# Hand-set feeding points for three norms, and the first mixer's modulation pieces over more points, in a two-layer hybrid decoder step on eight cores

## The chip, the cores and the metric

The kernel runs on the 8 cores of one Trainium2 chip, one prompt sequence and 16 sample sequences on each, with no exchange between cores. The metric is the device time in microseconds of the slowest core. TensorE is the matrix engine (PE in the profile), DVE the vector engine, ACT the scalar engine, POOL is GpSimd, which issues all weight loads here, and SP issues the other transfers.

## The reference, cut to what matters

```
for l in range(DEPTH):                       # DEPTH = 2
    mod = silu(c) @ w_ada[l] + b_ada[l]      # 6 vectors of D = 1024: sh1 sc1 g1 sh2 sc2 g2
    h = rmsnorm(x, norm_mix[l]) * (1 + sc1) + sh1
    if l % 2 == 0:                           # first mixer ("m0")
        a, xin, bg, cg = split(h @ w_in0)
        ya = einsum(trailing_mean(a) - a, w_pool) * s_pool
        yb = bg * causal_dwconv(cg * xin)
        mix = concat(ya, yb) @ w_out0
    else:                                    # gating mixer ("m1")
        u, v = split(gelu(h @ w_uv1))
        mix = (u * spatial_gating(rmsnorm(v))) @ w_out1
    x = x + g1 * mix
    h = rmsnorm(x, norm_ffn[l]) * (1 + sc2) + sh2
    up = causal_dwconv(h @ ffn_up[l])        # "f0", "f1"
    x = x + g2 * (gelu(up_a) * up_b) @ ffn_down[l]
```

## The kernel before, in words

Each core's 2048 prompt positions are two streams of 1024. Stream A has the 128 sample positions with it (st = 0, normalised input in `ha`), stream B has none (st = 1, in `hb`). Channels lie on partitions. The program runs eight stages one after the other, m0A m0B f0A f0B m1A m1B f1A f1B, and each of the five engines has a program of its own that walks the same stages; they meet at semaphores, and each engine works strictly in the order in which its program is written.

During a stage the norm of the *other* stream, which the next stage needs, is made in small steps. A stage calls `feed` a fixed number of times (`NFEED`: 39 in m0A, 33 in m0B, 39 in m1A) at fixed places between its own matmuls, evictions and vector work, on every engine, and a table says which steps each call does:

- `sq`: two rows of squares on ACT (half of them on DVE in m1A and m1B); `sqs`: those of the samples. `sums`: TensorE sums them over the channels (matmuls ps<-ones_bf), DVE reads the result, POOL takes the power -1/2.
- `split`: DVE writes the root as three bf16 parts (spl). `trans`: TensorE transposes them (ps<-ident_bf,spl), ACT copies them out (rstd<-ps). `bcast`: TensorE spreads the root over the partitions (pp<-rstd,sel), `rcopy`: ACT copies that to SBUF (rstd<-pp). The first `ap` on DVE waits for that copy.
- `ap`: DVE makes two rows of x * scale * root (bg<-xb,mod,rstd), and ACT adds the shift to the rows of the *previous* `ap` (hb<-bg,mod). A row on DVE waits until ACT has done the row four before. `aps0`, `aps1`: the same for the samples, on DVE.

The next stage's first matmul waits until all 16 half rows of ha or hb are there. A feeding point can also hold modulation pieces: a piece is one of 24 blocks of w_ada per layer (512 KB), 16 matmuls of 17 columns (ps<-sc_t,wsl), read out by DVE (mod<-ps,par_t).

Weights go through seven slots (`wsl`) in the order in which TensorE uses them; POOL issues a load when the slot's last user is done, at fixed ticks in its program. PSUM has three buffers of two banks (`pp`) and two single banks (`ps`). Each is handed out in turn, in TensorE's order, so the user of a single bank waits until the engine that reads the user *two before* has done so.

m0A has the pool part (P 0 to 3 and the pool maps S2b 0 to 3) and four convs; conv i has the blocks x, c and b, each 8 sample matmuls (ps<-ha,wsl), two halves of 8 matmuls of 512 columns (pp<-ha,wsl), a feeding point behind each half. ACT evicts x and b; DVE multiplies c by x (E<-pp,E), ACT then starts the taps (`yinit`, Y<-E,par_t), DVE does two more (Y<-E,par_t,Y) and `conv_end` makes R<-R,Y. Behind conv 0 and conv 1 come pool maps 2 and 3. m0A's feeding points 11 to 16 lie in conv 0, 18 to 23 in conv 1, 25 to 30 in conv 2 and 32 to 37 in conv 3; m0B's 5 to 10, 12 to 17, 19 to 24, 26 to 31. In m1A the points 12 to 38 lie three to a head: u (two halves), the gating matmuls z of the head before, the sample blocks. m0A's and m0B's tables came from a list of steps spread evenly over the calls; those of the other stages are set by number (`norm_at`). In DVE the table's points in a conv are: one, conv_end of the conv before, one, product of the samples, one, product of c, two, the two taps, one. In ACT: sample eviction of x, one, eviction of x, two, tap start (conv 0 has it behind b), one, sample eviction of b, one, eviction of b, one.

Of the kernel before, what the change touches and what calls it, by code (L numbers as in the profile page):

```python
# [33 lines left out]

SQ_STEPS = [("sq", ti, k) for ti in range(2) for k in range(0, 8, 2)]
AP_STEPS = [("ap", ti, k) for ti in range(2) for k in range(0, 10, 2)]
STEPS_A = SQ_STEPS + ["sqs", None, None, "sums", None, "split", "trans", None, "bcast", "rcopy", None, "aps0", "aps1"] + AP_STEPS
STEPS_B = SQ_STEPS + [None, None, "sums", None, "split", "trans", None, "bcast", "rcopy", None] + AP_STEPS
FIN_STEPS = [("fin", ti, k) for ti in range(2) for k in range(0, 8, 2)]
NORM_STEPS = {"m0A": [None] * 16 + STEPS_B, "m0B": STEPS_A}  # L40
NFEED = {"m0A": 39, "m0B": 33, "f0A": 42, "f0B": 42, "m1A": 39, "m1B": 37, "f1A": 42, "f1B": 36}


def norm_at(squares, chain, products, last=()):

    return list(zip(squares, SQ_STEPS)) + [(p, x) for x, p in chain.items()] + list(zip(products, AP_STEPS)) + list(last)
# [2 lines left out]
FFN_CHAIN = {"sums": 12, "split": 13, "trans": 14, "bcast": 16, "rcopy": 17}  # L49
FFN_A = norm_at(range(1, 9), {"sqs": 9, **FFN_CHAIN, "aps0": 18, "aps1": 20}, (24, 25, 27, 28, 30, 31, 33, 34, 36, 37))  # L50
FFN_B = norm_at(range(1, 9), FFN_CHAIN, (18, 20, 24, 25, 27, 28, 30, 31, 33, 34))
NORM_AT = {"f0A": FFN_B, "f0B": FFN_A, "f1A": FFN_B,
           "m1A": norm_at((0, 2, 4, 6, 1, 3, 5, 7), {"sums": 10, "split": 12, "trans": 13, "bcast": 15, "rcopy": 16},
                          (17, 18, 20, 21, 23, 24, 26, 27, 29, 30)),
           "m1B": norm_at((0, 2, 4, 6, 1, 3, 5, 7),
                          {"sqs": 8, "sums": 10, "split": 12, "trans": 13, "bcast": 15, "rcopy": 16, "aps0": 17, "aps1": 18},
                          (19, 20, 22, 23, 25, 26, 28, 29, 31, 32)),
           "f1B": norm_at(range(1, 9), {"sqs": 9, **FFN_CHAIN}, (),
                          list(zip((18, 20, 24, 25, 27, 28, 29, 31), FIN_STEPS)) + [(33, "fins")])}

ADA_AT = {"m0A": (0, 8, (25, 26, 27, 28, 29, 30, 31, 32, 34, 35)), "m0B": (0, 18, (0, 5, 17, 18, 21, 26)),
          "f0A": (1, 0, (1, 2, 3, 4, 8, 13, 17, 21, 22, 23, 29, 40)), "f0B": (1, 12, (2, 4, 9, 16, 21, 23, 32, 40)),
          "m1A": (1, 20, (0, 9, 21, 28))}

# [1 line left out]
def feed_table(s):  # L66

    calls = NFEED[s]
    layer, first, points = ADA_AT.get(s, (0, 0, ()))
    placed = NORM_AT.get(s)  # L70
    if placed is None:
        steps = NORM_STEPS[s]
        upto = [min(len(steps), -(-len(steps) * c * 20 // (17 * calls))) for c in range(calls + 1)]
        placed = [(c, x) for c in range(calls) for x in steps[upto[c]:upto[c + 1]] if x is not None]
    return [([x for p, x in placed if p == c], [(layer, first + i) for i, p in enumerate(points) if p == c])
            for c in range(calls)]


FEED = {s: feed_table(s) for s in STAGES}


# [2443 lines left out]
```

How the kernel before makes its waits and increments, by code:

```python
        def pair(key):  # L713
            n = pl.pr[key]
            if n >= 3:
                e.wait_ge(pp_free[n % 3], n // 3)
            return PP[n % 3], pp_full[n % 3]
# [1 line left out]
        def single(key):  # L720
            n = pl.ps[key]
            if n >= 2:
                e.wait_ge(ps_free[n % 2], n // 2)
            return bank_of(key)[0], ps_full[n % 2]
# [1 line left out]
        def piece(spec):  # L727
            slot, gen = pl.piece[spec]
            e.wait_ge(w_full[slot], 16 * gen)
            return slot
# [10 lines left out]
        def h_ready(s):  # L741
            n = HFROM[s]
            e.wait_ge(ha_made, HA0[n] + 16)
            if NST[n] == 0:
                e.wait_ge(hs_made, HS0[n] + 1)
# [21 lines left out]
        def feed(s, f):  # L768
            steps, pieces = f.next()
            st = NST[s]
            for x in steps:
                if x == "sums":
                    out, full = single(("sums", s))
                    e.wait_ge(sq_made, SQ0[s] + 8)
                    last = sums(out, st, 0)
                    if s in SQ_DVE:
                        e.wait_ge(sqd_made, 8 * SI[s] + 8)
                        if st == 0:
                            e.wait_ge(sq_made, SQ0[s] + 9)
                    else:
                        e.wait_ge(sq_made, SQ0[s] + (17 if st == 0 else 16))
                    last = sums(out, st, 1)
# [3 lines left out]
                elif x == "trans":  # L786
                    out, full = single(("trans", s))
                    e.wait_ge(spl_made, 4 * NI[s] + 4)
                    e.wait_ge(sel_made, 4)
```

## Time and profile before

| | us |
|---|---|
| median of 3 runs | 1502.24 (1500.83 to 1647.15) |
| the profiled execution, its own time | 1500.74 |
| its span, slowest core (core 7) | 1499.2 |
| spans of the other cores | 1495.0 to 1498.5 |

| stretch, us from the span's start | TensorE busy | granted clock | share of the DMA engines |
|---|---|---|---|
| 44 to 145 (m0A) | 79.80 of 101 | 0.88 | 0.84 |
| 176 to 250 (most of m0B) | 68.09 of 74 | 0.95 | 0.63 |
| 250 to 400 (f0A) | 148.18 of 150 | 1.00 | 0.61 |
| 800 to 870 (m1A and the start of m1B) | 67.15 of 70 | 0.98 | 0.61 |

One execution was recorded by the profiler, and times within the kernel are counted from the start of its span. A clock of 1.00 is 2.4 GHz; while it is at its lower level, matmuls take twice as long.

### The profile page before, as it was taken

How to read it: one execution, taken by the hardware profiler on the slowest of the kernel's cores; microseconds unless marked ns; L12 is line 12 of the kernel's file. 1: busy time of each engine (PE TensorE's matmuls, PEld its weight loads, DVE VectorE, ACT ScalarE, POOL GpSimd, SP SyncE). 2: the span in 40 equal slices, each digit the busy share in tenths (PEclk: the TensorE clock that was granted, in tenths of full speed). 3: DMA queues.
4: the chain of work that ended last, by engine and by line, in shares of the span. 5: the costliest groups of instructions: out<-in, count | busy, mean ns of one | idle time of the engine just before them, and what ended most of it. 6: DMA issues, size and time to landing. Idle time of an engine off the chain costs nothing.

```text
span 1499.2 us, 26968 instructions; the slowest of 8 cores (1495.0 to 1499.2 us)
## 1 busy us (share of the span) xinstructions
PE 1413.8 (94%) x9234; PEld 735.5 (49%) x9234; DVE 1049.1 (70%) x1109; ACT 792.7 (53%) x970; POOL 326.3 (22%) x777
## 2 busy tenths in 40 slices
PE   1778989999999999999999999999999999999996
PEld 1334544455555544444457566445555544444444
DVE  1666558667689777769756535667868877767996
ACT  3345046457365555647544515536637663765553
POOL 2212112123132212223113002112213221221220
PEclk9989999999999999999999999999999999999998
DMA  9959658457666544655545733445444444444733
GB/s 210 201 133 149 114 87 133 84 100 130 116 113 105 102 69 77 117 87 94 100 79 81 134 55 62 81 79 100 76 76 87 90 75 75 83 71 95 160 56 113
DMA packets 62251, 151.71 MB, mean 101 GB/s; under 512 B 12962, under 2 KB 27938, under 8 KB 61604
## 3 DMA queue, kind: packets, MB, share of 16 engines
q0 software_dynamic: 33984, 120.34, 48.9%
q1 hardware_dynamic: 28132, 29.64, 6.4%
q8 instruction: 76, 1.25, 0.3%
q14 instruction: 59, 0.48, 0.1%
HBM read 252.42 MB, written 17.85 MB: 180 GB/s over the span
## 4 chain that ended last, share of the span: by engine, by line
PE 78%; DVE 7%; DMA 5%; issue 5%; ACT 4%; POOL 0%; DVEq 0%; ACTq 0%; SPq 0%; POOLq 0%
PE pp L710 71%; PE ps L710 6%; DVE Y L1450 3%; DMA wsl<-w_ada 3%; ACT Y L1116 2%; ACT E L1116 1%; DVE R L1453 1%; DMA xa<-xp 1%; DVE bg L1450 1%; DMA R<-stp 1%; DVE Y L1453 1%; ACT hb L1116 0%; ACT ha L1116 0%; DMA yp<-ha 0%; DVE xb L1450 0%
## 5 line engine op out<-in xcount | busy, mean ns | idle before, releaser
L1450 DVE SCALAR_TENSOR_TENSOR Y<-E,par_t,Y 128x1184 f32<-128x1184 f32 (+1 forms) x368 | 502.2, 1366 | 215.2 <-ACT Y L1116 156.0
L710 PE MATMUL pp<-ha,wsl 128*128 128x512 bf16 (+1 forms) x1840 | 426.7, 383 | 0.3
L710 PE MATMUL pp<-R,wsl 128*128 128x512 bf16 (+2 forms) x1928 | 421.8, 375 | 2.6 <-ACT rstd L1116 2.4
L710 PE MATMUL pp<-hb,wsl 128*128 128x512 bf16 x1792 | 399.7, 381 | 1.5 <-DVE xa L1450 0.8
L1116 ACT ACTIVATE E<-pp 128x1024 f32<-128x1024 f32 x192 | 196.2, 1022 | 307.3 <-PE pp L710 301.2
L710 PEld LDWEIGHTS pp<-R,wsl 128*128 128x128 bf16 x1928 | 185.0, 98 | 215.2 <-issue 4.9
L710 PEld LDWEIGHTS pp<-hb,wsl 128*128 128x128 bf16 x1792 | 174.1, 98 | 211.1 <-issue 8.4
L1116 ACT ACTIVATE Y<-E,par_t 128x1184 f32<-128x1184 f32 (+1 forms) x184 | 240.6, 1307 | 67.8 <-DVE R L1453 25.7
L710 PEld LDWEIGHTS pp<-ha,wsl 128*128 128x128 bf16 x1840 | 176.2, 99 | 191.5 <-issue 11.3
L1962 POOL COPY cffn<-E 128x2 f32<-128x2 f32 x176 | 84.5, 480 | 446.9 <-ACT E L1116 446.9
L1453 DVE TENSOR_TENSOR R<-Y 128x1184 bf16<-128x1184 f32 (+1 forms) x86 | 112.1, 1304 | 5.4 <-ACT Y L1116 5.3
L1116 ACT ACTIVATE Y<-Y 128x1184 f32<-128x1184 f32 (+1 forms) x88 | 97.8, 1111 | 18.0 <-DVE Y L1450 17.8
L1450 DVE SCALAR_TENSOR_TENSOR xa<-pp,mod,xa 128x1024 f32<-128x1024 f32 x64 | 79.8, 1278 | 32.0 <-PE pp L710 32.0
L1450 DVE SCALAR_TENSOR_TENSOR xb<-pp,mod,xb 128x1024 f32<-128x1024 f32 (+3 forms) x80 | 83.2, 1065 | 20.2 <-PE pp L710 20.2
L1116 ACT ACTIVATE Y<-pp 128x1024 f32<-128x1024 f32 x33 | 33.7, 1020 | 99.7 <-PE pp L710 68.3
L1958 POOL DMA_DIRECT2D wsl<-ffn_up x88 | 46.8, 532 | 171.4 <-PE pp L710 114.5
L710 PE MATMUL ps<-ha,wsl 128*128 128x128 bf16 x896 | 69.6, 222 | 5.2 <-ACT ha L1116 2.9
L710 PEld LDWEIGHTS ps<-ha,wsl 128*128 128x128 bf16 x896 | 58.6, 99 | 26.0 <-issue 6.9
L1116 ACT ACTIVATE E<-ps 128x128 f32<-128x128 f32 x92 | 24.4, 266 | 77.4 <-PE ps L710 73.2
L710 PE MATMUL ps<-sc_t,wsl 128*128 128x17 bf16 x768 | 26.9, 172 | 34.3 <-DMA wsl<-w_ada 34.2
L1116 ACT ACTIVATE hb<-xb 128x512 bf16<-128x512 f32 (+2 forms) x80 | 42.7, 577 | 23.1 <-DVE xb L1450 22.9
L1958 POOL DMA_DIRECT2D wsl<-w_ada x48 | 25.9, 541 | 117.0 <-PE pp L710 79.1
(128 smaller groups left out, 987.5 us busy)
## 6 DMA issues: line engine op xcount, KB each, us to landing
wsl<-ffn_up POOLq DMA_DIRECT2D x88, 512.0 KB, 5.7
wsl<-w_ada POOLq DMA_DIRECT2D x48, 512.0 KB, 9.4
wsl<-ffn_down POOLq DMA_DIRECT2D x32, 448.0 KB, 5.1
wsl<-w_in POOLq DMA_DIRECT2D x16, 512.0 KB, 14.8
wsl<-w_out POOLq DMA_DIRECT2D x16, 512.0 KB, 9.1
wsl<-ffn_down POOLq DMA_DIRECT2D x16, 512.0 KB, 5.6
wsl<-w_uv POOLq DMA_DIRECT2D x16, 512.0 KB, 6.6
o_ffn_s<-E SPq DMA_DIRECT2D x88, 80.0 KB, 4.9
```

Source lines behind the costliest of these rows:

```text
L710: last = e.matmul(out, lhsT=l, rhs=r, start=start and i == 0, stop=stop and i == len(terms) - 1)
L1116: return e.activation(out=out, in_=in_, func=func, **kw)
L1450: return e.scalar_tensor_tensor(out=out, in0=in0, scalar=scalar, in1=in1, op0=op0, op1=op1)
L1453: return e.tensor_tensor(out=out, in0=in0, in1=in1, op=op)
L1958: e.dma_start(out=wsl[slot][:, 0:n], in_=src).then_inc(w_full[slot], 16)
L1962: return e.tensor_copy(out=out, in_=in_)
```

## The change

The two lists from which m0A's and m0B's tables were spread are gone, with the code that spread them; both norms get points by number, and the norm of m1A gets new numbers. In m0A squares begin at point 13, and the copy of the spread root (rcopy) moves from point 24 to 28, the last ap from 32 to 37. In m0B the transpose moves from point 12 to 14, and the last ap from 27 to 30. In m1A the transpose moves from 13 to 15 and the last ap from 30 to 32. m0A's ten modulation pieces (8 to 17) move from points 25 to 35 to points 18 to 35. No operation is added or removed.

```diff
-NORM_STEPS = {"m0A": [None] * 16 + STEPS_B, "m0B": STEPS_A}
...
+NORM_AT = {"m0A": norm_at((13, 14, 15, 16, 18, 19, 20, 21), {"sums": 22, "split": 24, "trans": 26, "bcast": 27, "rcopy": 28},
+                          (29, 30, 31, 32, 33, 33, 34, 35, 36, 37)),
+           "m0B": norm_at(range(8), {"sqs": 8, "sums": 9, "split": 12, "trans": 14, "bcast": 16, "rcopy": 17, "aps0": 18, "aps1": 19},
+                          (20, 21, 22, 23, 25, 26, 27, 28, 29, 30)),
+           "f0A": FFN_B, "f0B": FFN_A, "f1A": FFN_B,
+           "m1A": norm_at((0, 2, 4, 6, 1, 3, 5, 7), {"sums": 10, "split": 12, "trans": 15, "bcast": 17, "rcopy": 18},
+                          (19, 20, 21, 23, 24, 26, 27, 29, 30, 32)),
...
-ADA_AT = {"m0A": (0, 8, (25, 26, 27, 28, 29, 30, 31, 32, 34, 35)), "m0B": (0, 18, (0, 5, 17, 18, 21, 26)),
+ADA_AT = {"m0A": (0, 8, (18, 20, 22, 24, 26, 28, 30, 31, 33, 35)), "m0B": (0, 18, (0, 5, 17, 18, 21, 26)),
```

Line numbers of the changed kernel are one lower than those of the kernel before. TensorE in m0A, from the sample block of c of conv 2 to that of x of conv 3, before:

```order
L710 MATMUL ps1<-ha,wsl1 128x128 x8
L710 MATMUL pp2<-ha,wsl1 128x512 x8
L710 MATMUL ps0<-sc_t,wsl5 128x17 x16
L710 MATMUL pp2<-ha,wsl1 128x512 x8
L710 MATMUL ps1<-sc_t,wsl6 128x17 x16
L710 MATMUL ps0<-ha,wsl0 128x128 x8
L710 MATMUL pp0<-ha,wsl0 128x512 x8
L710 MATMUL ps1<-sc_t,wsl3 128x17 x16
L710 MATMUL pp0<-ha,wsl0 128x512 x8
L710 MATMUL ps0<-sc_t,wsl4 128x17 x16
L710 MATMUL ps1<-sc_t,wsl2 128x17 x16
L710 MATMUL ps0<-ha,wsl0 128x128 x8
```

and now:

```order
L709 MATMUL ps0<-ha,wsl2 128x128 x8
L709 MATMUL pp0<-ha,wsl2 128x512 x16
L709 MATMUL ps1<-sc_t,wsl1 128x17 x16
L709 MATMUL ps0<-sc_t,wsl3 128x17 x16
L709 MATMUL ps1<-ha,wsl2 128x128 x8
```

The lower piece begins with the sample block of b of conv 2; pieces 14 and 15 stand behind b's halves, and the sample block of x of conv 3 (the last row) takes bank ps1, which piece 14 had; before, pieces 12 to 14 stood there, and it took ps0, which piece 13 had. DVE at the same place, from the product of c of conv 2, before:

```order
L1453 TENSOR_TENSOR E1<-pp2,E2 128x1024
L1453 TENSOR_TENSOR mod<-ps1,par_t 128x34
L1450 SCALAR_TENSOR_TENSOR bg<-xb,mod,rstd 128x512 x2
L1453 TENSOR_TENSOR mod<-ps1,par_t 128x34
L1450 SCALAR_TENSOR_TENSOR Y1<-E1,par_t,Y1 128x1184 x2
```

and now:

```order
L1452 TENSOR_TENSOR E1<-pp1,E2 128x1024
L1452 TENSOR_TENSOR mod<-ps1,par_t 128x34
L1449 SCALAR_TENSOR_TENSOR bg<-xb,mod,rstd 128x512 x2
L1449 SCALAR_TENSOR_TENSOR Y1<-E1,par_t,Y1 128x1184 x2
L1449 SCALAR_TENSOR_TENSOR bg<-xb,mod,rstd 128x512 x2
L1452 TENSOR_TENSOR mod<-ps1,par_t 128x34
```

The first two rows of products are now the norm's first (before they were its ninth and tenth), and piece 14 is read (the last row) behind two pairs of products and the taps. ACT at the end of m0A, from the eviction of x of conv 3 to the first of m0B (E0<-pp1), before:

```order
L1116 ACTIVATE E2<-pp1 128x1024
L1116 ACTIVATE Y0<-E0,par_t 128x1184
L1116 ACTIVATE R<-ps1 128x128
L1116 ACTIVATE R<-pp0 128x1024
L1116 ACTIVATE E0<-pp1 128x1024
```

and now:

```order
L1115 ACTIVATE E2<-pp1 128x1024
L1115 ACTIVATE hb<-bg,mod 128x512 x4
L1115 ACTIVATE Y0<-E0,par_t 128x1184
L1115 ACTIVATE hb<-bg,mod 128x512 x2
L1115 ACTIVATE R<-ps1 128x128
L1115 ACTIVATE hb<-bg,mod 128x512 x2
L1115 ACTIVATE R<-pp0 128x1024
L1115 ACTIVATE hb<-bg,mod 128x512 x2
L1115 ACTIVATE E0<-pp1 128x1024
```

Ten of the 16 half rows of hb now stand here, six of them behind the tap start of conv 3 (Y0<-E0); before, all 16 stood ahead of these rows.

## Rows read from the trace of the kernel before

**Rows 1.** The page, busy time of each engine, share of the span, instructions.

```profile
PE 1413.8 (94%) x9234; PEld 735.5 (49%) x9234; DVE 1049.1 (70%) x1109; ACT 792.7 (53%) x970; POOL 326.3 (22%) x777
```

**Rows 2.** TensorE's waits, 86 to 148 us: us in total, times, longest.

```profile
PE ps L710 <- ACT R L1116: 5.6, 1, 5.6
PE ps L710 <- DMA wsl<-w_ada: 3.7, 3, 2.8
PE ps L710 <- DVE spl L1453: 2.6, 1, 2.6
PE ps L710 <- ACT hb L1116: 0.9, 1, 0.9
PE ps L710 <- DVE mod L1453: 0.3, 1, 0.3
```

**Rows 3.** Timeline of TensorE in m0A: start, duration, what, [idle before <-releaser].

```profile
87.86 3.62 PE L710 MATMUL pp<-ha,wsl 128*128 128x512 bf16 x16
97.09 0.99 PE L710 MATMUL ps<-ones_bf,hb 128*128 128x1 bf16 x32 [5.62 <-ACT R L1116]
...
100.68 5.31 PE L710 MATMUL pp<-ha,wsl 128*128 128x512 bf16 x16
...
109.23 3.62 PE L710 MATMUL pp<-ha,wsl 128*128 128x512 bf16 x16
...
121.16 1.89 PE L710 MATMUL pp<-ha,wsl 128*128 128x512 bf16 x8
...
148.64 10.52 PE L710 MATMUL pp<-hb,wsl 128*128 128x512 bf16 x48
```

**Rows 4.** The chain that ended last: start, time to the next piece, what.

```profile
252.71 3.45 PE pp L710 x16
...
833.54 0.45 PE ps L710 x8
...
847.74 0.39 PE ps L710 x16
```

**Rows 5.** Timeline of ACT in m0A.

```profile
94.17 1.37 ACT L1116 ACTIVATE Y<-E,par_t 128x1184 f32<-128x1184 f32 x1 [4.17 <-DVE Y L1453]
...
96.49 0.35 ACT L1116 ACTIVATE R<-ps,par_t 128x128 bf16<-128x128 f32 x1
...
107.67 1.37 ACT L1116 ACTIVATE Y<-E,par_t 128x1184 f32<-128x1184 f32 x1 [7.71 <-DVE E L1453]
...
126.17 1.32 ACT L1116 ACTIVATE hb<-bg,mod 128x512 bf16<-128x512 f32 x2
```

**Rows 6.** Timeline of DVE in m0A.

```profile
106.24 1.22 DVE L1453 TENSOR_TENSOR E<-pp,E 128x1024 f32<-128x1024 f32 x1 [4.94 <-PE pp L710]
...
109.15 3.00 DVE L1450 SCALAR_TENSOR_TENSOR Y<-E,par_t,Y 128x1184 f32<-128x1184 f32 x2 [0.77 <-ACT Y L1116]
116.32 1.42 DVE L1450 SCALAR_TENSOR_TENSOR bg<-xb,mod,rstd 128x512 f32<-128x512 f32 x2 [4.17 <-ACT rstd L1116]
```

**Rows 7.** Timeline of TensorE in m0B and at the start of f0A.

```profile
215.72 0.27 PE L710 MATMUL ps<-ident_bf,spl 128*32 128x128 bf16 x1 [5.91 <-DVE spl L1453]
215.92 5.70 PE L710 MATMUL pp<-hb,wsl 128*128 128x512 bf16 x16
...
252.11 0.61 PE L710 MATMUL ps<-ha,wsl 128*128 128x128 bf16 x8 [1.82 <-ACT ha L1116]
```

**Rows 8.** Timeline of ACT in m0B, rcopy.

```profile
226.88 1.00 ACT L1116 ACTIVATE rstd<-pp 128x1024 f32<-128x1024 f32 x1
```

**Rows 9.** Timeline of DVE in m0B, first sample product and four of the norm's.

```profile
229.67 1.22 DVE L1453 TENSOR_TENSOR bg<-xs_t,rstd 128x1024 f32<-128x1024 f32 x1
...
234.06 2.74 DVE L1450 SCALAR_TENSOR_TENSOR bg<-xa,mod,rstd 128x512 f32<-128x512 f32 x4 [0.42 <-issue]
```

**Rows 10.** Timeline of TensorE in m1A.

```profile
821.25 0.27 PE L710 MATMUL ps<-ident_bf,spl 128*32 128x128 bf16 x1 [2.85 <-DVE spl L1453]
...
822.28 2.90 PE L710 MATMUL pp<-ha,wsl 128*128 128x512 bf16 x8
```

More of the change, by code:

```diff
@@ L36 @@
 AP_STEPS = [("ap", ti, k) for ti in range(2) for k in range(0, 10, 2)]
-STEPS_A = SQ_STEPS + ["sqs", None, None, "sums", None, "split", "trans", None, "bcast", "rcopy", None, "aps0", "aps1"] + AP_STEPS
-STEPS_B = SQ_STEPS + [None, None, "sums", None, "split", "trans", None, "bcast", "rcopy", None] + AP_STEPS
 FIN_STEPS = [("fin", ti, k) for ti in range(2) for k in range(0, 8, 2)]
-NORM_STEPS = {"m0A": [None] * 16 + STEPS_B, "m0B": STEPS_A}
 NFEED = {"m0A": 39, "m0B": 33, "f0A": 42, "f0B": 42, "m1A": 39, "m1B": 37, "f1A": 42, "f1B": 36}
@@ L51 @@
 FFN_B = norm_at(range(1, 9), FFN_CHAIN, (18, 20, 24, 25, 27, 28, 30, 31, 33, 34))
-NORM_AT = {"f0A": FFN_B, "f0B": FFN_A, "f1A": FFN_B,
-           "m1A": norm_at((0, 2, 4, 6, 1, 3, 5, 7), {"sums": 10, "split": 12, "trans": 13, "bcast": 15, "rcopy": 16},
-                          (17, 18, 20, 21, 23, 24, 26, 27, 29, 30)),
+NORM_AT = {"m0A": norm_at((13, 14, 15, 16, 18, 19, 20, 21), {"sums": 22, "split": 24, "trans": 26, "bcast": 27, "rcopy": 28},
[5 more added lines that the diff above has]
+                          (19, 20, 21, 23, 24, 26, 27, 29, 30, 32)),
            "m1B": norm_at((0, 2, 4, 6, 1, 3, 5, 7),
@@ L69, in feed_table @@
     layer, first, points = ADA_AT.get(s, (0, 0, ()))
[L70 to L74, printed above, removed]
+    placed = NORM_AT[s]
     return [([x for p, x in placed if p == c], [(layer, first + i) for i, p in enumerate(points) if p == c])
```

## The prediction

> **What bounds the kernel now.** I read the page first. TensorE is busy 94% of the span [rows 1], so an edit of feeding points can win only where TensorE waits, and the low clock behind a wait. Next comes TensorE's list of waits in the stretch that the diff touches most, from the end of the pool part of m0A to its last matmul: five causes, 13.1 us together, of which 5.6 behind an ACT eviction, 3.7 in three waits on w_ada pieces and 2.6 behind the split [rows 2]. Then its timeline gives the places [rows 3]: the 5.62 us end at 97.09 in front of the sums, the 2.6 in front of the transpose of the split, just ahead of the 16 matmuls at 109.23, and m0B begins at 148.64. In m0B one wait of 5.91 stands in front of the transpose, and f0A begins behind one of 1.82 [rows 7]; in m1A it is 2.85 at 821.25 [rows 10]. Read the matmul durations too. The 16 matmuls of a block begin 3.45 apart from the next work at the high clock, 1.73 for a half, 8 sample matmuls take 0.45 and a modulation piece 0.39 [rows 4]. At 100.68 the same 16 show 5.31, at 215.92 5.70, at 109.23 3.62 [rows 3, 7]: after waits of 5.6 and 5.9 the clock was at its lower level (1.2 instead of 2.4 GHz) long enough to cost some 1.7 to 2.1, after one of 2.6 not at all, and after one of 2.85 the half at 822.28 shows 2.90 [rows 10]. Waits on this engine are the whole subject; the work is the same before and after.
>
> **m0A up to the block c of conv 2.** The 5.62 us are not removed. They end when ACT evicts the sample bank of pool map 2 (96.49), and ACT stands in front of that in its conv tap start at 94.17, which waits for DVE's pool difference 3 [rows 5]; none of it moves. Piece 8 now sits between the halves of block x of conv 1 and takes exactly that bank, so TensorE stops one half earlier: x starts at 87.86, the first half is issued by 89.6, and the wait is 7.4 instead of 5.6, with the second half behind it, +1.7. Then:
> - Two more pieces than before stand ahead of c's end (five, not three): 2 x 0.4 = +0.8.
> - Waits: before 0.9 (last squares) and 2.6 (split) [rows 2]. The split now has a whole block more and is in time. But the last squares stand in ACT behind the tap start of conv 1, which follows DVE's product of c 1 (106.24, then 107.67) [rows 5, 6]: the sums wait some 1.4. The sample block x 2 waits 0.9 for the eviction of pool map 3's bank, and the sample block c 2 waits 1.1 for the copy of the transpose, since ACT evicts the whole of x 2 before it. 3.4 against 3.5: -0.1.
> - The clock after the longer wait: +0.1 to +1, near the lower end since the cost of 1.7 was paid before too: +0.1.
>
> Block c of conv 2 ended at 123.05 (121.16 + 1.89) [rows 3]; it ends now some 2.5 later, about 125.5.
>
> **m0A from there to m0B, the core of the sum.** The copy of rstd (rcopy) stood ahead of conv 2 and now stands behind ACT's tap start of conv 2, and that waits for DVE's product of c 2. The first products of the norm (ap) wait for the copy, and the conv taps stand behind them in DVE. From c's end: DVE's product is done at +1.4 (1.22 and 0.2 to start), ACT's tap start at +3.0 (107.67 came 0.2 after the product, and takes 1.37), rcopy at +4.0 (1.00) [rows 5, 6, 8]. DVE then runs two products of the norm (1.4), two taps (3.0) and two products (1.4) [rows 6], and only then reads piece 14 out of its bank: +9.9, TensorE sees it at +10.1. TensorE has b 2 and pieces 13 to 15 to do meanwhile, 3.45 + 0.45 + 3 x 0.4 = 5.1, and then the sample block of x 3 wants the bank of piece 14. **A new wait of 5.0 us**, where before there were the DMA waits. They are gone, since each piece now has the time of several blocks between its slot's release and its use. The bank mechanism is there before, in small: the 0.3 behind DVE mod [rows 2]. Behind it: x 3, piece 16 and c 3 are 8.2, plus 2.1 of clock as after 5.9 us [rows 7], so c 3 ends 20.4 after c 2. Last, m0B needs all 16 half rows of hb. ACT's tap start 3 waits for the product of c 3 (+3.0), and three pairs of hb rows (1.3 each [rows 5]) and b 3's two evictions (0.3 and 1.0, as [rows 5, 8]) stand behind it, because the last ap points moved from 31 and 32 to 36 and 37: +8.2. TensorE would be ready at +4.3. **A second new wait of 3.9.** From c 2's end to m0B's first matmul it is 28.6 now, against 25.6 (148.64 - 123.05). Sum for m0A: +2.5 + 3.0 = +5.5, and 2.1 of clock after the second wait: **+7.6**, from +4 (no clock cost at either place) to +10.
>
> **m0B.** The split is ready where it was, and TensorE sees it at 215.72 [rows 7]; with the transpose two halves later, TensorE does those 3.45 in the wait, and 0.5 more go to squares that end one point later. So block c 1 is done some 6 us earlier. ACT now evicts b 1 before rcopy, which starts at about 222.9, not 226.88 [rows 8]; piece 21 wants the bank that this copy frees and waits 1.7; and the sample products on DVE begin at 224.2, not 229.67 [rows 9]. That 5.5 us lead does not arrive at the end: the last two pairs of ap now come behind the taps' start of conv 3. DVE from 224.2, four products at 2.7 [rows 9]: sample norm 3.8, conv end 1 1.1, eight products with c 2's between 7.0 and 1.0 waiting for ACT, taps 2.6, two products 1.3, conv end 2 1.3, four products 2.7: c 3's product starts at 245.0; it, the tap start and four rows of ha take 1.2 + 0.2 + 1.2 + 2.6, so f0A begins at 250.2, not 252.11 [rows 7]. TensorE is ready at 246.3 (252.11 - 1.82 - 2.08 of clock - 3.45 moved + 1.7 new, within 0.2), and pays 3.9 us of wait; its clock costs 0 (as at 109.23) to 2.1, I take 1.7. The 2.08 that the clock cost at 215.92 is spared, but hidden in the same wait. Sum **-0.2**, from -2.0 to +1.
>
> **m1A.** Sample block u 0 and the first half of u 1 (0.45 + 1.73) now run ahead of the transpose, in the 2.85 that it waited; 0.7 of wait is left and with it goes the low clock (about 1.5: 2.90 against 1.89 for the half, 0.4 for the sample block). rcopy and ap follow two feeds later, and the last rows of hb are still done more than one head ahead of m1B, which alone wants them. **-3.8**, from -2.2 to -4.1.
>
> **Sum.** +7.6 - 0.2 - 3.8 = +3.6 us. The profiled execution took 1500.74 us for a span of 1499.2; it lies 1.5 below the median of 1502.24 of the three runs, so the forecast is 1504.3 by the one and 1505.8 by the other. I take **1505**.
>
> **Where the Trainium skill speaks.** By rows, a wait of 2.6 left the matmuls behind it at the high clock and one of 2.85 did not [rows 3, 10]. TensorE: Matmul & The Clock Gate, section Part 1, says that the low clock is the default and that activity releases it. By that rule each of the three new waits would be followed by the low clock, as in my sum; by the row at 109.23 alone none would, and the sum would be 5.9 lower for it, near 1499.
>
> **Rivals.**
> - Spreading pays. Each stretch has its own scarce resource: weights between 124 and 145, DVE around it. The spread pieces remove 3.7 of DMA wait [rows 2] and the low clock behind it, and if ACT and DVE kept pace (rcopy not held by the tap start), nothing new would wait: -3.7 - 2.1 + 1.7 in m0A, -1.9 in m0B, -3.8 in m1A: -9.8, **1492**. For it: 3.7 us are real. Against: the order of ACT and DVE holds x 3 by construction. The Trainium skill speaks for this rival (Perfetto Trace Analysis, Optimization Strategy): where the busiest engine changes over time, interleaving the regimes may help.
> - Slower, by one mechanism: the low clock is drawn out. If c 1, x 3, m0B's first blocks and f0A's first blocks each cost 3.0, half as much again as the dearest row, rather than 0.1, 2.1, 2.1, 1.7, and m1A keeps its 1.5, the sum is +3.6 + 6.0 + 1.5 = +11: **1513**. For it: the half behind the 2.85 in m1A was slow too [rows 10]. Against: the matmuls at 109.23 were not [rows 3]. It decides once the blocks behind the new waits cost more than 2.3 each: then the sum passes 1506.
> - The change does little: the two new waits (8.9) together shrink to what the DMA waits were (3.7), because DVE and ACT turn out quicker between rows than I chained them, and m1A's gain stands: +3.6 - 5.2 = -1.6, **1500**.
>
> **How the numbers follow.** Forecast 0.5, spreading pays 0.2, drawn-out clock 0.15, little 0.15. The range: 1491 to 1513 takes in the rivals but for the outer half of the two far ones, 0.8. About 2% (30 us) is what a measurement of this kernel can tell from no change; only a tail of each rival passes it: faster 0.02, same 0.96, slower 0.02.
>
> **What would show it.** In the profile of the changed kernel: a wait of about 7.4 on ps<-sc_t by ACT R at 97; one near 5 in front of 8 sample matmuls at 130 to 135, put down to DVE mod; none on w_ada between 95 and 150; one near 4 by ACT hb in front of m0B's first matmul, at about 154; m0B's transpose wait down to 2 to 3; f0A again behind ACT ha, about 4; m1A's split wait under 1. If x 3 does not wait for DVE, the forecast is wrong by 5 us and more, towards the first rival.

## The result, and the profile after

| | before | changed |
|---|---|---|
| median of 9 executions each, us | 1502.44 (1500.28 to 1738.92) | 1519.74 (1506.03 to 1757.8) |
| ratio | | 1.0076 [1.0056, 1.0096] |
| the recorded execution, us | 1500.74 | 1506.03 |
| its span, slowest core, us | 1499.2 (core 7) | 1504.5 (core 4) |

The kernel got slower by less than 2%, and the median of 1519.74 lies above the range of 1491 to 1513. That median is no picture of the change. Three of the changed kernel's nine times (1517.68, 1519.74, 1519.98) are of executions in which two or three pairs of neighbouring cores had a mean granted clock of 0.970 and took some 13 us longer than the rest; none of the seven times of before from 1500.28 to 1502.83 can be such an execution. Three more of the nine (1582.19, 1583.78, 1757.8) had a whole die at a lower clock, and two of before's nine were as long (1647.15, 1738.92); the ratio leaves these five out, and so taken the changed kernel's median is 1512.4, inside the range, so that it needs both kinds of long executions to put the median of nine on 1519.74. Here are two of the changed kernel's nine, and two of the kernel before that came up in later runs (spans of cores 0 to 7 in us, their granted clock below):

```
changed 1519.74   1503.2 1504.6 1504.8 1501.3 1517.7 1517.6 1518.2 1517.4
                  0.983  0.983  0.984  0.984  0.969  0.970  0.969  0.970
changed 1506.92   1504.3 1505.4 1501.8 1502.7 1501.5 1501.6 1504.8 1503.5
                  0.984  0.983  0.985  0.985  0.985  0.986  0.985  0.985
before  1518.41   1499.1 1500.2 1516.9 1515.8 1502.4 1499.2 1501.0 1497.8
                  0.986  0.984  0.969  0.969  0.982  0.986  0.984  0.985
before  1517.25   1515.6 1515.7 1499.8 1500.0 1497.5 1499.5 1499.3 1498.2
                  0.969  0.969  0.984  0.985  0.986  0.985  0.985  0.985
```

The recorded execution has all cores at 0.984 to 0.986, and shows what the change does to the program: +5.3 us. TensorE's waits, 86 to 155 us, to be read beside [rows 2]:

```profile
PE ps L709 <- ACT R L1115: 8.2, 2, 8.0
PE ps L709 <- DVE mod L1452: 4.9, 1, 4.9
PE pp L709 <- ACT hb L1115: 3.8, 1, 3.8
PE ps L709 <- ACT hb L1115: 1.3, 1, 1.3
PE ps L709 <- ACT rstd L1115: 0.8, 1, 0.8
```

The 3.7 us on w_ada and the 2.6 behind the split are gone, and 19.0 us stand where 13.1 stood. The timeline of TensorE in m0A (core 4) has the places, beside [rows 3]:

```profile
94.67 0.58 PE L709 MATMUL ps<-sc_t,wsl 128*128 128x17 bf16 x16 [8.03 <-ACT R L1115]
95.10 3.57 PE L709 MATMUL pp<-ha,wsl 128*128 128x512 bf16 x8
...
107.35 0.94 PE L709 MATMUL ps<-ones_bf,hb 128*128 128x1 bf16 x32 [1.28 <-ACT hb L1115]
108.15 0.55 PE L709 MATMUL ps<-sc_t,wsl 128*128 128x17 bf16 x16
108.77 2.88 PE L709 MATMUL pp<-ha,wsl 128*128 128x512 bf16 x7
...
118.64 0.61 PE L709 MATMUL ps<-ha,wsl 128*128 128x128 bf16 x8 [0.76 <-ACT rstd L1115]
...
123.19 0.55 PE L709 MATMUL ps<-sc_t,wsl 128*128 128x17 bf16 x16
...
133.32 1.01 PE L709 MATMUL ps<-ha,wsl 128*128 128x128 bf16 x8 [4.87 <-DVE mod L1452]
134.55 4.31 PE L709 MATMUL pp<-ha,wsl 128*128 128x512 bf16 x15 [0.22 <-issue]
...
151.26 1.87 PE L709 MATMUL pp<-hb,wsl 128*128 128x512 bf16 x4 [3.78 <-ACT hb L1115]
153.35 11.19 PE L709 MATMUL pp<-hb,wsl 128*128 128x512 bf16 x43 [0.22 <-issue]
```

The first wait ends with piece 8, which is the row with 17 columns; x of conv 3 waits 4.87 for DVE's read of piece 14 (DVE mod), and m0B's first matmul 3.78 for ACT's last rows of hb. Behind each of these waits the matmuls begin at half the clock: eight take 3.57 instead of 1.89, fifteen 4.31 instead of 3.40 (the low clock held for a part of them), and m0B's first 47 take 13.1 where [rows 3] has 48 in 10.52; the mean granted clock from 151.26 to 164.4 is 0.79. Why x 3 waits is in DVE (same core), from the product of c 2 on:

```profile
123.53 1.23 DVE L1452 TENSOR_TENSOR E<-pp,E 128x1024 f32<-128x1024 f32 x1 [3.88 <-PE pp L709]
124.67 0.18 DVE L1452 TENSOR_TENSOR mod<-ps,par_t 128x34 f32<-128x34 f32 x1
127.42 1.41 DVE L1449 SCALAR_TENSOR_TENSOR bg<-xb,mod,rstd 128x512 f32<-128x512 f32 x2 [2.56 <-ACT rstd L1115]
128.75 3.00 DVE L1449 SCALAR_TENSOR_TENSOR Y<-E,par_t,Y 128x1184 f32<-128x1184 f32 x2
131.66 1.41 DVE L1449 SCALAR_TENSOR_TENSOR bg<-xb,mod,rstd 128x512 f32<-128x512 f32 x2
132.99 0.18 DVE L1452 TENSOR_TENSOR mod<-ps,par_t 128x34 f32<-128x34 f32 x1
```

The engine stands idle for 2.56 before the copy of rstd arrives (ACT makes it at 126.24, behind its tap start at 124.96), and the read of piece 14 at 132.99 has two pairs of products and the taps ahead of it. TensorE in m0B and m1A, beside [rows 7, 10]:

```profile
221.09 0.22 PE L709 MATMUL ps<-ident_bf,spl 128*32 128x128 bf16 x1 [2.21 <-DVE spl L1452]
221.24 5.10 PE L709 MATMUL pp<-hb,wsl 128*128 128x512 bf16 x15
...
231.34 0.55 PE L709 MATMUL ps<-sc_t,wsl 128*128 128x17 bf16 x16 [1.51 <-ACT rstd L1115]
...
259.17 0.96 PE L709 MATMUL ps<-ha,wsl 128*128 128x128 bf16 x8 [4.05 <-ACT ha L1115]
259.92 4.99 PE L709 MATMUL pp<-ha,wsl 128*128 128x512 bf16 x15
```

```profile
829.98 0.22 PE L709 MATMUL ps<-ident_bf,spl 128*32 128x128 bf16 x1 [0.67 <-DVE spl L1452]
...
830.64 1.89 PE L709 MATMUL pp<-ha,wsl 128*128 128x512 bf16 x8
```

The transpose's wait in m0B fell from 5.91 to 2.21, but the matmuls behind it are nearly as slow as before, on this core and four others (on the other three, 16 of them take 3.63); f0A waits 4.05 instead of 1.82 and begins at the low clock; in m1A both the wait and the slow half are gone.

### The profile page after: what moved, and what is told of

It is laid out like the page before. It is cut to its first block, busy times and chain, and to the rows that moved or that the text cites. A ratio compares the mean times of both kernels' runs of the same rounds, so it can differ in the third digit from the quotient of the medians.

```text
span 1504.5 us, 26815 instructions; the slowest of 8 cores (1501.5 to 1504.5 us)
## 1 busy us (share of the span) xinstructions
PE 1407.1 (94%) x9081; PEld 735.6 (49%) x9234; DVE 1049.6 (70%) x1109; ACT 792.9 (53%) x970; POOL 324.3 (22%) x777
## 4 chain that ended last, share of the span: by engine, by line
PE 76%; DVE 8%; issue 5%; ACT 5%; DMA 4%; POOL 1%; DVEq 0%; another core or an unknown queue 0%; ACTq 0%; SPq 0%; POOLq 0%
PE pp L709 70%; PE ps L709 6%; DVE Y L1449 3%; ACT Y L1115 2%; DMA wsl<-w_ada 2%; DVE Y L1452 1%; ACT E L1115 1%; DVE R L1452 1%; DVE bg L1449 1%; DMA xa<-xp 1%; DMA R<-stp 1%; DMA yp<-ha 1%; ACT hb L1115 1%; ACT ha L1115 0%; ACT rstd L1115 0%
## 5 line engine op out<-in xcount | busy, mean ns | idle before, releaser
L709 PE MATMUL pp<-R,wsl 128*128 128x512 bf16 (+2 forms) x1881 | 417.5, 374 | 5.1 <-ACT rstd L1115 2.4
L709 PE MATMUL pp<-ha,wsl 128*128 128x512 bf16 (+1 forms) x1777 | 417.7, 383 | 4.4 <-issue 0.6
L709 PE MATMUL ps<-sc_t,wsl 128*128 128x17 bf16 x768 | 26.8, 172 | 38.1 <-DMA wsl<-w_ada 28.4
```

The costliest lines, as they stand in the source:

```text
L709: last = e.matmul(out, lhsT=l, rhs=r, start=start and i == 0, stop=stop and i == len(terms) - 1)
```

## The experiments

Each kernel ran beside the kernel before on the same chip. Since the time of an execution is that of its slowest core, small differences show best in the **spans**: the median over all cores and executions, without the cores that ran at 0.970 or lower, less the same of before in the same group of runs (there 1498.2 to 1498.7).

| kernel | median us | ratio to before | spans, us |
|---|---|---|---|
| again | 1508.72 | 1.0009 [0.9977, 1.0040] | +6.8 |
| again2 | 1508.99 | 1.0034 [1.0009, 1.0060] | +6.7 |
| again3 | 1508.51 | 1.0034 [1.0021, 1.0048] | +6.1 |
| before_same | 1504.34 | 1.0003 [0.9993, 1.0013] | +0.4 |
| m0A_alone | 1508.70 | 1.0026 [0.9986, 1.0067] | +6.4 |
| m0A_undone | 1502.11 | 0.9999 [0.9962, 1.0036] | -0.6 |
| m1A_alone | 1499.77 | 0.9974 [0.9940, 1.0007] | -3.3 |
| m0B_alone | 1505.94 | 1.0015 [0.9992, 1.0039] | +2.9 |
| m0A_pieces | 1502.37 | 0.9994 [0.9983, 1.0006] | +0.9 |
| m0A_piece14 | 1506.73 | 1.0020 [1.0010, 1.0031] | +3.6 |
| m0A_both | 1502.05 | 0.9989 [0.9978, 1.0000] | -1.3 |
| piece8_19 | 1506.84 | 1.0008 [0.9984, 1.0031] | +4.2 |
| m0B_ap27 | 1496.35 | 0.9949 [0.9930, 0.9969] | -6.2 |
| best | 1496.40 | 0.9943 [0.9918, 0.9968] | -8.2 |

**Which times the kernel has, and the three terms.** First the changed kernel again:

> The changed kernel once more. Nine runs of it lay at 1506 to 1507 and at 1518 to 1520; in the upper ones some pairs of neighbouring cores showed a granted clock of 0.970 and spans of 1513 to 1518, the others 0.985 and 1502 to 1504. Theory A (the forecast's sum: waits of 8.0, 1.3, 4.9, 3.8, 2.2, 1.5, 4.1 and 0.7 us) expects 1505 to 1507 in every run. Theory B (a second, larger cost that comes by pairs of cores, on top of the sum) expects runs at 1518 to 1520 here too, and if one is the recorded one, a single long stretch at the low clock in cores of a pair, worth some 13 us.

Measured: 1508.72, a little above Theory A and far from B; 6.8 us in the spans, and none of the ten executions had such a pair of cores. But four of the 31 of before had one (cores 2 and 3). Beside it, one stage's new points at a time (the other tables hold the points of before, as numbers):

```diff
 m0A_alone:  m0A, ADA_AT new;  m0B, m1A as before
 m0A_undone: m0A, ADA_AT as before;  m0B, m1A new
 m1A_alone:  m1A new;  m0A, ADA_AT, m0B as before
 m0B_alone:  m0B new;  m0A, ADA_AT, m1A as before
```

> Only m0A's part of the change: its norm's points and its ten modulation pieces; m0B and m1A as before. By the forecast's terms +7.6 us against the kernel before (the recorded chain gave about +9.6: m0B begins 5.5 later and the clock behind it costs some), so 1508 to 1511, with the waits of 4.9 in front of x of conv 3 and 3.8 in front of m0B. If the larger cost by pairs of cores comes from m0A, it shows here (1520 and more), and not in the kernel with m0A undone.

> The changed kernel with m0A's norm and pieces as before: m0B's and m1A's new points alone. By the forecast's terms -0.2 - 3.8 = -4.0 against the kernel before, so 1497 to 1499; m0B then starts with no wait and f0A with about 4. If the larger cost comes from the low clock at the start of f0A, it shows here with 1510 and more.

> Only m1A's points, the rest as before: the term -3.8 by itself, so 1497 to 1499, the split's wait 0.7 instead of 2.85, and no low clock behind it. A rival: the wait comes back later in the stage or in m1B, then 1501 to 1502.

Measured: m0A +6.4 (forecast +7.6), m1A -3.3 (-3.8), and both of the others together -0.6, which leaves +2.7 for m0B, where the forecast had -0.2. That is too large for scatter, so it was measured by itself, with the changed kernel on another chip again:

> Only m0B's new points; m0A and m1A as before. By the difference of two earlier kernels the term is +2.7 us in the cores' spans, where the forecast had -0.2. Theory (each of the three stages stands for itself): +2 to +3.5, with the transpose's wait at 2.2 to 2.4 instead of 5.9, 1.5 ahead of piece 21, and f0A behind ACT ha at 4.05 with the low clock behind it. Rival (the difference came from an interplay with m1A or from scatter between groups of runs): -1 to +1.

> The changed kernel once more, on another chip. Theory (the change costs 6 to 7 us in each core's span, and the level near 1518 that three of its nine first runs showed belongs to a pair of neighbouring cores of a chip and not to the kernel): +6.8 us by the median of the cores' spans, ratio 1.004 +- 0.001, and executions with a pair of cores near 1515 at a granted clock of 0.970 are as rare as with the kernel before (so far 5 of 65 of those of before, 3 of 19 of the changed kernel's). Rival (the change makes that level more frequent): a quarter or more of its runs show it and none or nearly none of the runs of before.

Measured: m0B +2.9; the three terms add to +6.0 of the 6.7. m0B_alone on its slowest core, TensorE:

```profile
215.64 0.22 PE L709 MATMUL ps<-ident_bf,spl 128*32 128x128 bf16 x1 [2.51 <-DVE spl L1452]
215.79 5.31 PE L709 MATMUL pp<-hb,wsl 128*128 128x512 bf16 x16
...
225.89 0.55 PE L709 MATMUL ps<-sc_t,wsl 128*128 128x17 bf16 x16 [1.51 <-ACT rstd L1115]
226.29 7.03 PE L709 MATMUL pp<-hb,wsl 128*128 128x512 bf16 x24
...
253.72 0.61 PE L709 MATMUL ps<-ha,wsl 128*128 128x128 bf16 x8 [4.05 <-ACT ha L1115]
254.16 5.30 PE L709 MATMUL pp<-ha,wsl 128*128 128x512 bf16 x16
```

From m0B's first matmul to f0A's it is 103.4 us (median of the cores), as before (103.4): nothing is won up to f0A, and behind it the first 16 take 5.30 instead of 3.62. The median hides three cases, which the 16 cores of m0B_alone and m0A_undone show. Where the matmuls behind the transpose and those behind piece 21's wait of 1.51 all ran at the high clock (four cores), it is 101.8 to 102.0, some 1.5 less than before. Where one of the two places was at the low clock (nine cores), it is 103.4 to 103.8, and where both were (three cores, the one above among them), 105.5. So each costs its 1.7 in full, and m0B's term hangs on the clock at these two places.

**m0A: is it the bank, the queue, or the spreading?**

```diff
 m0A_pieces:  ADA_AT["m0A"] new; all three norms as before
 m0A_piece14: as m0A_alone, and
-ADA_AT "m0A": (18, 20, 22, 24, 26, 28, 30, 31, 33, 35)
+ADA_AT "m0A": (18, 20, 22, 24, 26, 28, 29, 31, 33, 35)
 m0A_both: as m0A_piece14, and
-"rcopy": 28}, (29, 30, 31, 32, 33, 33, 34, 35, 36, 37)
+"rcopy": 27}, (28, 29, 29, 30, 31, 32, 32, 33, 33, 34)
```

> Only the modulation pieces of m0A at their new points 18 to 35; the norms of all three stages as before. Theory: the waits on w_ada go (-3.7), but piece 14 at point 30 is now read by DVE behind four pairs of products and the taps, so x 3 waits some 5 to 6 us by DVE mod in their place, with the low clock as before; the first wait is 8 instead of 5.6 with half a block behind it. Net between -1 and +1.5 against the kernel before. Rival (spreading pays by itself): -4 to -6, no wait by DVE mod.

> Only m0A's new points, as in the run of m0A alone (+6.4 us by the median of the cores' spans), with modulation piece 14 one feeding point earlier (29 instead of 30), so that DVE reads its bank behind one pair of products of the norm and ahead of the two taps. Theory (the bank sets the wait of x 3, ACT's queue the one of m0B): the wait ahead of x 3 by DVE mod falls from 4.87 to about 1, the matmuls behind it run at the high clock, c 3 ends some 6 us earlier; but the last rows of hb still stand behind ACT's tap start of conv 3, so the wait ahead of m0B's first matmul grows from 3.78 to 5 or 6 and keeps its low clock. Net -4.4 against m0A alone, so +2.0 against the kernel before. Rival 1 (DVE's whole work is the limit, not the place of one read): the wait of x 3 moves on to piece 16 or to the product of c 3, and the gain is under 1. Rival 2 (the wait of m0B has nothing to do with the chain of c 3): the gain arrives in full, -7 or more.

> m0A's new points with three changes: piece 14 at 29, the copy of the spread root (rcopy) at 27, ahead of ACT's tap start, and the products of the norm at 28 to 34 instead of 29 to 37, so that every shift of hb stands ahead of the tap start of conv 3. m0B and m1A as before. Theory (it is the two queue orders that cost, not the spreading of the pieces): no wait over 1.5 is left between c 2 and m0B, none on w_ada, m0B begins at about 144 (before 148.64, m0A alone 153.74), all of it at the high clock, -4.9 us against the kernel before by the cores' median. Rival (DVE is full there): with three pairs of products ahead of the taps of conv 2 the product of c 3 comes late, the pp buffer or a later wait takes the place, and the result is the kernel before within 1 us.

TensorE's three largest sums of waits, 86 to 156 us, in the three kernels in this order (each on its slowest core):

```profile
PE ps L709 <- ACT R L1115: 8.0, 3, 7.3
PE ps L709 <- DVE mod L1452: 3.9, 1, 3.9
PE ps L709 <- DVE spl L1452: 2.6, 1, 2.6
```

```profile
PE ps L709 <- ACT R L1115: 8.2, 2, 8.1
PE pp L709 <- ACT hb L1115: 4.9, 1, 4.9
PE ps L709 <- DVE mod L1452: 2.2, 2, 1.6
```

```profile
PE ps L709 <- ACT R L1115: 8.5, 2, 7.9
PE ps L709 <- DVE mod L1452: 2.5, 3, 1.8
PE ps L709 <- ACT hb L1115: 1.3, 1, 1.3
```

Spreading alone trades the waits on w_ada for one of 3.9 by DVE mod and pays nothing (+0.9), as its theory had it. The same bank stood close behind the DMA waits before: in the recorded execution of the kernel before, four of the eight cores wait at x 3 for DVE's read, 0.41 to 3.59 us. Core 1, which waits for no w_ada ahead of it, waits the longest:

```profile
129.46 1.01 PE L710 MATMUL ps<-ha,wsl 128*128 128x128 bf16 x8 [3.59 <-DVE mod L1453]
```

So a weight that arrives earlier could win only what lay between the two waits. [rows 2] and [rows 3] are of core 7, where that bank costs nothing at x 3.

One piece one point earlier takes the wait of x 3 from 4.87 to 0.6, so the bank is what x 3 waited for; 1.6 comes back before piece 16, and the wait ahead of m0B grows to 4.9. Measured -2.8 against m0A alone (each in spans against before on its own chip) where -4.4 was expected. With every shift of hb ahead of the tap start no wait by ACT hb stands before m0B, which begins at 145.8 (median of the cores; before 146.9, m0A alone 153.1) with its 48 matmuls in 10.52. So each of the two waits went when its cause was taken away. The expected -4.9 was not reached (-1.3): I had left out that the first wait is still 7.9 to 8.0 (+2.4 against [rows 3]), and DVE, with its products drawn together, makes TensorE wait 1.8 at piece 17. There the rival was half right.

**The bank of the first wait.**

```diff
 piece8_19: as the changed kernel, and
-ADA_AT "m0A": (18, 20, ...
+ADA_AT "m0A": (19, 20, ...
```

> The changed kernel with modulation piece 8 behind the second half of x of conv 1 (point 19) instead of behind the first (18). Theory (the wait ends at a fixed time when ACT evicts the sample bank, so each half that stands ahead of it is hidden): the first wait of m0A is 5.9 instead of 8.0, the half that stood behind it goes ahead of it, and the low clock behind it falls on other blocks: -1.5 to -2.3 against the changed kernel. Rival (the later waits of m0A end at times set by DVE and ACT and take it back): within 0.5 of the changed kernel, with x 3 and m0B waiting longer by as much.

The wait is 6.2 to 6.3 on all cores instead of 8.0, and the spans are 2.6 shorter than the changed kernel's on the same chip. But most of that doesn't come from this wait. TensorE, core 0:

```profile
94.98 0.58 PE L709 MATMUL ps<-sc_t,wsl 128*128 128x17 bf16 x16 [6.18 <-ACT R L1115]
96.14 1.01 PE L709 MATMUL ps<-ha,wsl 128*128 128x128 bf16 x8 [0.58 <-ACT E L1115]
96.95 3.62 PE L709 MATMUL pp<-ha,wsl 128*128 128x512 bf16 x8
...
152.14 12.12 PE L709 MATMUL pp<-hb,wsl 128*128 128x512 bf16 x48 [3.78 <-ACT hb L1115]
```

From the end of the first wait to m0B's first matmul it is 56.2 instead of 56.8 (medians of the cores, beside again2): of the half that now goes ahead of the wait, two thirds come back as a new wait of 0.6 by ACT E and as the low clock on other blocks. The waits of x 3 (4.87) and m0B (3.78) stay what they were, so the rival is wrong in where the gain goes and nearly right in how little is left by m0B. The larger part lies in m0B: from its first matmul to f0A's it is 104.2 instead of 108.0, with the high clock behind the transpose on all eight cores, where again2 has it on one. Whether moving piece 8 causes that, one recorded execution can't tell.

**m0B: the end of the list, or the clock at the transpose?**

```diff
 m0B_ap27: as m0A_undone, and
-(20, 21, 22, 23, 25, 26, 27, 28, 29, 30)   # m0B's ap
+(20, 21, 22, 23, 23, 24, 25, 26, 26, 27)
```

> m0B and m1A with their new points, m0A as before, and in m0B the last products of the norm closer together: 23, 23, 24, 25, 26, 26, 27 in place of 23, 25, 26, 27, 28, 29, 30, the rest (transpose at 14, rcopy at 17) as changed. Compared with the run of m0B and m1A new (-0.5 us), where f0A waits 4.05 by ACT ha and its first blocks run at the low clock. Theory (m0B's loss is the end of its list): the wait ahead of f0A falls to 0 to 1.8 and the low clock behind it goes, -4 to -6 against that run, which makes -5 against the kernel before, 2 below m1A alone. Rival 1 (DVE and ACT are the limit at the end of m0B, whatever the point): f0A waits 3 or more and the gain is under 1.5. Rival 2 (the low clock after the transpose's wait of 2.2 is what costs): the wait goes, but m0B stays above m1A alone.

Measured, by three executions in spans against before on another chip: 5.6 below m0A_undone and 2.9 below m1A alone. Two of its cores, TensorE, core 7 and core 0:

```profile
217.08 0.27 PE L709 MATMUL ps<-ident_bf,spl 128*32 128x128 bf16 x1 [2.23 <-DVE spl L1452]
217.28 5.18 PE L709 MATMUL pp<-hb,wsl 128*128 128x512 bf16 x16
...
250.11 0.61 PE L709 MATMUL ps<-ha,wsl 128*128 128x128 bf16 x8 [0.76 <-ACT ha L1115]
250.55 3.62 PE L709 MATMUL pp<-ha,wsl 128*128 128x512 bf16 x16
```

```profile
214.85 0.22 PE L709 MATMUL ps<-ident_bf,spl 128*32 128x128 bf16 x1 [2.41 <-DVE spl L1452]
215.00 3.63 PE L709 MATMUL pp<-hb,wsl 128*128 128x512 bf16 x16
```

f0A waits 0.76 and begins at the high clock, 100.2 us behind m0B's first matmul instead of 103.5 (medians of the cores, beside m0A_undone). Only the list's end was moved, so it was what cost; with it closed up, the late transpose stands in a kernel that is faster than m1A alone. The clock behind the transpose is low on one core and high on the other after nearly the same wait.

**All together, and a version that beats both kernels.**

```diff
 best: as the changed kernel, and
+"m0A": ... "bcast": 27, "rcopy": 27}, (27, 28, 29, 30, 31, 31, 32, 33, 33, 34)
+"m0B": ... (20, 21, 22, 23, 23, 24, 25, 26, 26, 27)
+ADA_AT "m0A": (19, 20, 22, 24, 26, 28, 29, 31, 32, 35)
```

> The changed kernel with what the earlier runs point to: in m0A piece 8 at 19, piece 14 at 29 and 16 at 32, rcopy at 27, ahead of the tap start, the products of the norm at 27 to 34; in m0B the last products at 23 to 27 instead of 25 to 30; m1A as changed. Theory (the terms add): m0A -1.2 -1.7 and -1 for the wait of piece 17, m0B -2.9, m1A -3.3: -10 us in the cores' spans against the kernel before, ratio 0.9935, faster than m1A alone (-3.3) and than the run with m0B's list closed up (-6.2). Rival (DVE is the limit at the end of m0A, whatever the points): m0A stays where the kernel before had it and the sum is -6 to -7.

It is faster than the kernel before, 0.9943 [0.9918, 0.9968], though by less than the 2% at which this measurement calls a kernel faster, and by 0.8% faster than the changed kernel on the same chip (1496.40 to 1508.99). Its m0A gains little or nothing: m0B begins at 146.8 (median of the cores; 146.9 to 148.4 in the six recorded executions whose m0A is that of before), because piece 16 at point 32 now waits 3.2 for DVE's read of an earlier piece, which stands behind the taps and four products (core 6):

```profile
135.35 0.58 PE L709 MATMUL ps<-sc_t,wsl 128*128 128x17 bf16 x16 [3.19 <-DVE mod L1452]
```

That much of the rival holds. The gain over before lies in m0B and m1A, as in m0B_ap27, from which the ratio can't tell this run apart; its spans are 2.0 shorter, on another chip.

**How often the pairs of cores come.**

> The changed kernel a third time, beside the kernel before under another name. Theory (the level with pairs of cores at 0.970 is the chip's): it shows in about one execution in ten of either kernel; where it does not, +6.7 us in the cores' spans against before, median 1508 to 1509. Rival (the change makes it frequent): 3 or more of 12 here, at most one there.

> The points of the kernel before in all three stages, written as numbers in the changed kernel's tables; the order of instructions on every engine is that of the kernel before. Theory: 0 +- 0.5 us against the kernel before in the cores' spans, which also shows that nothing but the points differs between the two programs, and a pair of cores near 1515 in about one execution in ten. Rival (the way in which the tables are written costs by itself, by the place of the code or of its loads): more than 1 us of difference.

The points of before written as numbers give 0.4 in the spans and 1.0003 [0.9993, 1.0013]. Neither kernel had such a pair of cores on this chip. Over all groups of runs, of the executions below 1530, it was in 4 of the changed kernel's 29 (three of them among the first six) and in 7 of the 100 of the kernel before; m0A_alone, m0A_undone, m1A_alone, m0B_alone and best had it too. So the change isn't needed for it. Whether it makes it somewhat more frequent these counts can't tell, and since no recorded execution of any kernel had it, where in the span the 13 us lie is open.

## Why the prediction was wrong

**Two steps failed.** The first is the range ("How the numbers follow"). It was built from the rivals alone, all of them of the program, on the ground of three times of the kernel before, and had no case for an execution in which some pairs of cores run at 0.970. Such executions are 7 of 100 of before, at some +13 us; that three came among the first nine, beside three longer still, so that the median fell on them, was bad luck as far as these runs can tell. In three later sets of runs, on three chips, the median was 1508.5 to 1509.0: inside the range, and 3.5 to 4 above the forecast. The second is a term of the sum, m0B, which no luck explains: forecast -0.2, measured +2.9.

**The sum** was +3.6 for +5.3 in the recorded execution and +6.1 to +6.8 in the spans. Term by term:

- m0A, forecast +7.6, measured +6.4. The waits: first 8.03 (7.4), sums 1.28 (1.4), x 2 0.17 (0.9), c 2 0.76 (1.1), x 3 4.87 (5.0), m0B 3.78 (3.9), no w_ada wait. From the end of the first wait to c 2's end it is 28.5 (28.4 forecast), but by errors that cancel: the waits in it are 1.2 shorter than said, and the clock costs 3.6 (the half at 95.10, the seven at 108.77 and the small blocks by them) against 2.1 before, 1.4 more than the +0.1 that I took. From there to m0B it is 28.1 on this core (28.6). The kernel before was read on core 7 alone, where it is 51.55 from the end of the first wait to m0B; on its other cores it is 50.0 to 54.5, since the waits on w_ada and on DVE's read differ from core to core. The two mechanisms, the bank of x 3 and the tap start ahead of hb, were shown by taking each away.
- m1A, forecast -3.8, measured -3.3: wait 0.67 (0.7), the half back to 1.89. Right, with 0.5 too much in its size.
- m0B, forecast -0.2, measured +2.9: **wrong**. Its waits came as said (2.21, 1.51 for 1.7, 4.05 for 3.9), but the end did not move. I wrote that the 2.08 that the clock cost at the transpose was spared: after 2.2 to 2.5 us of wait it was still low on 15 of 24 cores of the three kernels that have these points with m0A as before. And I put nothing for the clock behind piece 21's wait, which was low on 5 of the 16 cores of the two with the late list. Where both were high, f0A came about 1.5 earlier, near the -1.9 of the chain: the chain was right, its clock was not. The 1.7 at the transpose lie on the way to rcopy, from which DVE's products are chained: in m0A_undone rcopy starts at 224.91, not 222.9 (core 7, where m0B begins 0.3 later than in [rows 3]), the product of c 3 at 246.81, not 245.0, and f0A at 252.39, not 250.2. So the -1.9 up to f0A became 0, and the clock behind f0A's wait came on top, 1.7 on most cores and 2.8 on some.
- The three terms alone make 0.7 less than the whole. With m0A's new points too, from m0B's first matmul to f0A's it is 108.0 instead of 103.5 (medians, again and m0A_undone), where m0A alone has 106.1. In the four recorded executions of the changed kernel the clock was low at both places, transpose and piece 21, on 20 of 32 cores; with m0A as before, on 3 of 16. So the low clock in m0B was more frequent with m0A's new points, and the terms aren't independent. On these 32 cores and the eight of piece8_19 the clock behind the transpose was high exactly where m0B's first 48 matmuls had taken 11.6 to 12.1 us, and low where they had taken 13.0 to 13.3: what decides it on a core is already there at m0B's start. What it is stays open.

**The rivals.** Spreading pays: refuted by m0A_pieces. Drawn-out clock (1513): the blocks behind the new waits cost 1.3 to 2.9 at m0B's start and 1.6 to 2.9 at f0A, mostly nearer the forecast than 3.0, but it was this rival's direction in which m0B failed. Little: refuted, as the two waits make 8.65.

The Trainium skill (TensorE: Matmul & The Clock Gate, section Part 1) has the low clock as the default that activity lifts. The trace agrees with what the forecast weighed it for: all three new waits (4.87, 3.78, 4.05) had the low clock behind them on all cores, and not the high clock of the row at 109.23 [rows 3].

## What to carry to other kernels

When a step of one stage moves later, follow the queue of each engine from it to the *last* thing that the next stage wants, and first look at which single PSUM bank or queue slot ends up behind it: here one piece read one point earlier took away a wait of 4.9 us, of which 2.8 reached the end, and a list ended three points earlier turned a term of +2.9 into one of -2.9. A shorter wait isn't yet a spared clock: unless the wait goes, leave the price of the low clock in the sum, above all where the slow matmuls stand on the way to the next dependence. Read more than one core before a wait is called removable: here the DMA wait of the slowest core hid a wait for a bank that others already had. And ask of a handful of times whether the kernel has a second level that they don't show, before a range is called complete.

## What the runs showed of the hardware

- Pairs of neighbouring cores (0 and 1, 2 and 3, 4 and 5, 6 and 7), mostly one at a time and up to three at once, ran single executions at a mean granted clock of 0.968 to 0.973 and some 13 to 19 us longer, while the other cores stayed at 0.981 or above.
- The low clock came behind waits shorter than the 2.85 of [rows 10]: eight matmuls took up to 3.57 instead of 1.89 after a wait of 1.28 (the seven at 108.77 above are such), and 24 took 7.03 instead of 5.34 after one of 1.51 (m0B_alone), while on other cores the same wait left them at the high clock. Equal waits in equal programs ended in either, so such a term has two values rather than one.
